# A 64-token recurrent branch: values after the scores instead of before, and the whole step list reordered

## The edit

The 4 steps `V` (values for all 512 tokens) and `hgO` go. In their place, steps `X` multiply the normalised input, by tokens and in three matmuls of high and low parts, with the scores of four heads at a time (half 0 and half 1, eight tiles each), and a B step `vi` multiplies the result with the value columns of the weights. The input is loaded a second time for this. STEPS is rewritten: `C` goes to the start (between the token tiles of the norm), then the convolution tiles, and the decay tiles `f` last, with their chain by pairs of heads. The dt product uses 16 matmuls instead of 24 and the sums over dt 2 instead of 20. ScalarE's Silu replaces a sigmoid and a multiplication on VectorE. The third batch of branch B's norm goes, and the buffers are laid out anew. The core of the diff:

```diff
-STEPS = [("norm",), ("lb",),
-    ("A", "f", 0), ("A", "f", 1), ("B", "q", 0), ("A", "f", 2), ("A", "f", 3), ("hgA", 0), ("B", "q", 1),
...
-    ("A", "V", 0), ("dtc",), ("hgE", 0), ("hgB", 1), ("hgL", 2), ("B", "C", 0), ("hgC", 0), ("hgE", 1), ("hgB", 2), ("hgL", 3),
-    ("A", "V", 1), ("hgC", 1), ("hgE", 2), ("hgB", 3), ("B", "C", 1), ("hgC", 2), ("hgE", 3), ("own",),
-    ("A", "V", 2), ("hgC", 3), ("B", "z", 1), ("own2",), ("T", "C", 0),
-    ("A", "V", 3), ("hgS",), ("B", "z", 2), ("hgP",), ("cconv",), ("B", "z", 3), ("hgO",), ("segin",),
-    ("B", "xq", 0),
-    ("A", "S", 0), ("B", "xq", 1), ("dtL",),
...
-    ("A", "S", 22), ("sT", 6),
-    ("A", "S", 23), ("tailload",), ("sflush",), ("sY", 6), ("ssmn", 1),
-    ("sT", 7), ("T", "ssm", 1), ("B", "brssm", 2), ("sY", 7), ("B", "brssm", 3), ("T", "ssm", 2),
-    ("ssmn", 2), ("B", "brssm", 4), ("B", "brssm", 5), ("T", "mg", 0), ("B", "out", 0), ("T", "mg", 1), ("B", "out", 1),
+STEPS = [("norm",), ("B", "C", 0), ("lb",), ("memTload",),
+    ("A", "S", 0), ("A", "S", 1), ("dt",), ("dtT",), ("A", "S", 2), ("dtg",), ("B", "C", 1), ("dtd",),
+    ("A", "S", 3), ("T", "C", 0), ("B", "z", 0), ("dtc",), ("segin",), ("cconv",), ("A", "S", 4), ("dtL",), ("cact",), ("B", "z", 1),
...
+    ("A", "S", 21), ("xload", 0), ("T", "xa", 0), ("sT", 6), ("B", "brxa", 0),
+    ("A", "S", 22), ("xload", 1), ("sY", 6), ("B", "brxa", 1), ("B", "brssm", 0),
+    ("A", "S", 23), ("csilu", 23), ("B", "brssm", 1),
+    ("A", "f", 0), ("sT", 7), ("B", "q", 0),
+    ("A", "f", 1), ("sY", 7), ("hgA", 0), ("hgL", 0), ("B", "q", 1), ("hgB", 0), ("xhi", 0), ("qsilu",), ("hgE", 0), ("own", 0), ("hgC", 0),
+    ("A", "f", 2), ("T", "q", 0), ("ownload",), ("xlo", 0), ("own2", 0), ("B", "gate", 0), ("ssmq", 1),
+    ("A", "f", 3), ("hgA", 1), ("hgL", 1), ("ssmn", 1), ("hgB", 1), ("hgE", 1), ("own", 1), ("hgC", 1), ("hgS", 0), ("B", "gate", 1), ("xhi", 1),
+    ("gsig", 0), ("gsig", 1),
+    ("A", "f", 4), ("T", "ssm", 1), ("own2", 1), ("xlo", 1), ("B", "og", 0),
+    ("A", "f", 5), ("hgA", 2), ("hgL", 2), ("hgB", 2), ("hgE", 2), ("own", 2), ("hgC", 2), ("hgS", 1), ("B", "brssm", 2), ("xhi", 2), ("xhi", 3),
+    ("A", "f", 6), ("own2", 2), ("xlo", 2), ("xlo", 3), ("B", "brssm", 3),
+    ("A", "f", 7), ("hgA", 3), ("hgL", 3), ("hgS", 2), ("B", "og", 1), ("hgB", 3), ("X", 0, 0), ("hgE", 3), ("X", 0, 1), ("X", 0, 2), ("own", 3), ("hgC", 3), ("own2", 3),
+    ("X", 0, 3), ("X", 0, 4), ("ogsilu",), ("X", 0, 5), ("X", 0, 6), ("hgS", 3), ("X", 0, 7), ("B", "vi", 0), ("hgQ", 0), ("hgN", 0),
+    ("X", 1, 0), ("X", 1, 1), ("X", 1, 2), ("X", 1, 3), ("X", 1, 4), ("X", 1, 5), ("X", 1, 6), ("X", 1, 7), ("T", "hg", 0),
+    ("B", "vi", 1), ("hgQ", 1), ("hgN", 1), ("B", "brhg", 0), ("T", "hg", 1), ("lastload",), ("B", "brhg", 1),
+    ("T", "mg", 0), ("B", "out", 0), ("T", "mg", 1), ("B", "out", 1),
...
-NSLAB_OF = {"f": 1, "S": 1, "V": 2, "wk": 2}
-SSM_BATCH = ((0, 4), (4, 7), (7, 8))
+NSLAB_OF = {"f": 1, "S": 1, "wk": 2}
+SSM_BATCH = ((0, 4), (4, 8))
...
-                if kind == "V":
-                    wait_slab(n)
-                    for i in range(TT):
-                        if i % 2 == 0:
-                            wait(pe, "a_evac", use + i // 2 - 1)
-                        c = slice(i * P, (i + 1) * P)
-                        for k in range(KT):
-                            m, w = n + k // 4, slice(k % 4 * 256, k % 4 * 256 + 256)
-                            if i == 0 and k == KT // 2:
-                                wait_slab(m)
-                            hi, lo = w_hi[ORDER[m] % HI_RING], w_lo[SLOT[m]]
-                            for j, (l, rr) in enumerate(((h_hi, hi), (h_lo, hi), (h_hi, lo))):
-                                ins = mm(bank[(use + i // 2) % 2][:, i % 2 * 256:i % 2 * 256 + 256], l[:, k, c],
-                                         rr[:, w], start=k == 0 and j == 0, stop=k == KT - 1 and j == 2)
-                                if i == TT - 1 and k == KT - 1 and j > 0:
-                                    ins.then_inc(sem("slab_used"), 1)
-                        if i == 1:
-                            ins.then_inc(sem("v_half"), 1)
-                    return
...
+            def scores_by_tokens(half, k):
+                use = A_USE["X", half, k]
+                if k == 0:
+                    pe.wait_ge(sem("ht_lo"), TT)
+                    pe.wait_ge(sem("AT_lo"), 2 * half + 2)
+                wait(pe, "a_evac", use - 1)
+                w, hs = slice(k * P, (k + 1) * P), slice(4 * half, 4 * half + 4)
+                for t in range(TT):
+                    for j, (l, rr) in enumerate(((ht_hi, AT_hi), (ht_hi, AT_lo), (ht_lo, AT_hi))):
+                        last = mm(bank[use % 2][:, 0:4 * OWN], l[:, t, w], rr[:, t, hs, :].rearrange("p h t -> p (h t)"),
+                                  start=t == 0 and j == 0, stop=t == TT - 1 and j == 2)
+                last.then_inc(sem("ax"), 1)
...
+                if kind == "vi":
+                    return [(UNIT["vi", c], sxt[c][:, k, j, :], ("a_evac", A_USE["X", c, KT - 1] + 1), k * P, P, j * P,
+                             k % 2, k < 2, k >= KT - 2) for k in range(KT)]
...
-                    for j, (l, rr) in enumerate(((wdt_hi, h_hi), (wdt_hi, h_lo), (wdt_lo, h_hi))):
-                        last = mm(bank[5][0:H, :], l[:, k, :], rr[:, k, :],
-                                  start=k == 0 and j == 0, stop=k == KT - 1 and j == 2)
+                    for j, rr in enumerate((h_hi, h_lo)):
+                        last = mm(bank[5][0:2 * H, :], wdt_st[:, k, :], rr[:, k, :],
+                                  start=k == 0 and j == 0, stop=k == KT - 1 and j == 1)
...
-                for t in range(TT):
-                    for u in range(t + 1):
-                        mm(bank[6][:, t * H:(t + 1) * H], (lt if u == t else ones)[:], dta_past[:, u, :],
-                           start=u == 0, stop=u == t)
+                now, before = dta_past[:].rearrange("p t h -> p (t h)"), dta_sum[:].rearrange("p t h -> p (t h)")
+                mm(bank[6][:, 0:TT * H], lt[:], now, start=True, stop=False)
+                mm(bank[6][:, 0:TT * H], ones[:], before, start=False, stop=True)
...
+            def hg_scores(i):
+                d, a = banks_of(("hgS", i))
+                b = i % 2
+                pe.wait_ge(sem("own_ready"), i + 1)
+                pe.wait_ge(sem("hg_ki"), i + 1)
+                for q in range(2):
+                    QR, KR, QI, QT = (ot[:, b, n, q, :] for n in range(4))
+                    mm(bank[d][0:OWN, q * OWN:q * OWN + OWN], KR, QR, start=True, stop=True)
+                    mm(bank[d][0:OWN, P + q * OWN:P + q * OWN + OWN], KI[:, b, q, 0:OWN], QI, start=True, stop=True)
+                    for t in range(TT):
+                        last = mm(bank[a][:, t * P + q * OWN:t * P + q * OWN + OWN], KI[:, b, q, t * P:(t + 1) * P], QT,
+                                  start=True, stop=True)
...
-            def hg_output():
-                pe.wait_ge(sem("AT_act"), 4)
-                pe.wait_ge(sem("AT_dve"), 1)
-                pe.wait_ge(sem("a_evac"), A_USE["V", 3] + 2)
-                for h in range(GROUPS):
-                    for t in range(TT):
-                        last = mm(bank[6 + h // 4][0:OWN, (h % 4) * P:(h % 4 + 1) * P], AT[:, t, h, :],
-                                  V[:, t, h * P:(h + 1) * P], start=t == 0, stop=t == TT - 1)
-                last.then_inc(sem("small"), 1)
...
+            def norm_weights():
+                pe.wait_ge(sem("pre_in"), 16)
+                for half in range(2):
+                    mm(bank[half][:], ones[0:1, :], pre_row[:, 512 * half:512 * half + 512], start=True, stop=True).then_inc(sem("pre_ps"), 1)
             def norm_transposes():
+                norm_weights()
                 for t in range(TT):
-                    pe.wait_ge(sem("xn"), t + 1)
+                    pe.wait_ge(sem("xn"), 2 * t + 2)
                     if t >= 2:
                         pe.wait_ge(sem("h_lo"), 2 * t - 2)
                     for k in range(KT):
                         last = nc.tensor.transpose(bank[4 + 2 * (t % 2) + k // 4][:, k % 4 * P:(k % 4 + 1) * P],
-                                                   xn[t % 2][:, k * P:(k + 1) * P], ident[:])
+                                                   h_tok[:, t, k * P:(k + 1) * P], ident[:])
                     last.then_inc(sem("x_T"), 1)
+                    if t:
+                        own_tokens("C", 0, (t - 1,))
+                own_tokens("C", 0, (TT - 1,))
...
+            def conv_silu(j):
                 act.wait_ge(sem("conv"), j + 1)
-                wait(act, "xmul", j)
-                sigmoid(xsig[:], cv[j // 3 % 2][:, j % 3, :]).then_inc(sem("xsig"), 1)
...
+            def token_high_part(t):
+                if t == 0:
+                    wait_small(act, ("sY", GROUPS - 1))
+                act.wait_ge(sem(f"xt_in{t}"), 16)
```

(176 more changed lines are left out.)

491 lines of the change are left out of this document (230 added, 261 removed), and 37 rows, old and new, of the table STEPS.

## The program it belongs to

```python
def layer(x, mem, ...):                       # x: (512, 1024) float32
    h = rmsnorm(x, norm_mix_pre)
    hq, hf, hi, hog, sz, sxbc, sdt, xq, gate_logits = split(h @ w_in)
    y_hg  = hgrn2_mixer(hq, hf, hi, hog, ...)     # branch A, 8 heads of 128
    y_ssm = mamba2_mixer(sz, sxbc, sdt, ...)      # branch B, causal conv, 8 groups
    y_xa  = memory_cross_attention(xq, rmsnorm(mem), w_mem_kv)
    g = sigmoid(gate_logits)
    merged = g[0]*(y_hg @ w_br_hg) + g[1]*(y_ssm @ w_br_ssm) + g[2]*(y_xa @ w_br_xa)
    x = x + rmsnorm(merged @ w_out)
    g, u = split(rmsnorm(x) @ w_ffn_up)
    return x + rmsnorm((silu(g) * u) @ w_ffn_down)

def hgrn2_mixer(q, f_logit, i, og, ...):
    q = silu(q); f = lb + (1 - lb) * sigmoid(f_logit); k = 1 - f; v = i
    # chunks of 32 tokens; state over all earlier tokens. Written as one sum:
    # o[t] = sum over s <= t of A[t, s] * v[s], A from q, k and products of f
    o = o * rsqrt(mean(o * o) + EPS) * gn_w
    return o * silu(og)

def mamba2_mixer(z, xbc, dt, ...):
    xbc = silu(causal_conv4(xbc) + conv_b)        # 4096 channels
    ...                                           # scores, decays, own tokens' rows
    y = y * silu(z); y = y * rsqrt(mean(y * y by group) + EPS) * norm_w
```

## The kernel as it stood

| | |
|---|---|
| time, median of 3 runs (lowest to highest) | 574.54 us (573.33 to 575.58) |
| the profiled execution's own time | 576.37 us |
| its span on the slowest core (of 564.3 to 574.6) | 574.6 us |
| PE busy | 524.7 us (91%) |
| PEld, DVE, ACT, POOL busy | 336.9, 296.8, 191.6, 96.1 us |
| the chain that ended last: PE, DVE, issue, ACT, DMA | 83%, 8%, 3%, 3%, 2% |
| DMA mean rate | 225 GB/s, 129.22 MB |

### One profiled run, no edit

The page is one execution under the profiler, slowest core; times in us unless marked ns, Lnnn a source line. Parts: engine busy times, 40 slices in busy tenths (PEclk is TensorE's granted clock), DMA queues, the critical chain, the costliest instruction groups (busy, mean ns, idle before and its releaser), DMA issues.

```text
span 574.6 us, 7174 instructions; the slowest of 8 cores (564.3 to 574.6 us)
## 1 busy us (share of the span) xinstructions
PE 524.7 (91%) x2688; PEld 336.9 (59%) x2688; DVE 296.8 (52%) x488; ACT 191.6 (33%) x337; POOL 96.1 (17%) x60
## 2 busy tenths in 40 slices
PE   1799999999999999998999999999999566599995
PEld 1676657876796855766656867864667422233331
DVE  1811135471215355697756838866788653324431
ACT  3532215323401624442355352423222310322221
POOL 2033113303300231331113330112131000000000
PEclk9999999798999999999999989999899777789988
DMA  8967568346355797745888261187999799999970
GB/s 199 330 230 211 191 213 250 119 147 212 92 196 165 235 311 220 259 150 177 254 273 271 81 217 64 50 250 231 313 338 339 198 328 327 330 275 335 336 260 18
DMA packets 35714, 129.22 MB, mean 225 GB/s; under 512 B 4256, under 2 KB 4512, under 8 KB 35424
## 3 DMA queue, kind: packets, MB, share of 16 engines
q1 hardware_dynamic: 35152, 125.88, 68.1%
q10 hardware_dynamic: 528, 2.88, 1.8%
HBM read 128.48 MB, written 0.26 MB: 224 GB/s over the span
## 4 chain that ended last, share of the span: by engine, by line
PE 83%; DVE 8%; issue 3%; ACT 3%; DMA 2%; POOL 1%; SPq 0%; DVEq 0%; ACTq 0%
PE bank L629 31%; PE bank L580 30%; PE bank L563 8%; DMA x_seen<-in_x 2%; DVE cv L1187 2%; PE bank L637 2%; PE bank L782 1%; PE bank L799 1%; PE bank L744 1%; PE bank L755 1%; PE bank L690 1%; PE bank L758 1%; POOL w_lo L528 1%; PE bank L765 1%; PE bank L735 1%
## 5 line engine op out<-in xcount | busy, mean ns | idle before, releaser
L528 POOL TENSOR_TENSOR w_lo<-raw,w_hi 128x1024 fp32r<-128x1024 f32 x38 | 93.1, 2455 | 337.9 <-ACT w_hi L834 337.9
L580 PE MATMUL bank<-h_hi,w_hi 128*128 128x512 f32 (+1 forms) x264 | 106.3, 403 | 2.3 <-issue 2.3
L580 PE MATMUL bank<-h_lo,w_hi 128*128 128x512 f32 (+1 forms) x264 | 103.2, 391 | 0.0
L580 PE MATMUL bank<-h_hi,w_lo 128*128 128x512 f32 (+1 forms) x264 | 103.0, 390 | 0.0
L885 ACT ACTIVATE btmp<-bank 64x512 f32<-64x512 f32 x51 | 29.9, 593 | 143.1 <-PE bank L629 142.8
L629 PE MATMUL bank<-raw,own_st 128*64 128x512 f32 (+1 forms) x288 | 76.5, 615 | 0.0
L1187 DVE SCALAR_TENSOR_TENSOR cv<-xpad,cols,cv 128x512 f32<-128x512 f32 x72 | 70.1, 973 | 2.5
L580 PEld LDWEIGHTS bank<-h_hi,w_hi 128*128 128x128 f32 x264 | 51.4, 195 | 27.4 <-issue 17.3
L580 PEld LDWEIGHTS bank<-h_hi,w_lo 128*128 128x128 f32 x264 | 51.3, 194 | 10.1
L580 PEld LDWEIGHTS bank<-h_lo,w_hi 128*128 128x128 f32 x264 | 51.4, 195 | 8.9
L869 ACT ACTIVATE xpad<-bank 128x512 f32<-128x512 f32 x24 | 14.4, 598 | 102.0 <-PE bank L580 102.0
(11 more groups left out here) (271 smaller groups left out, 640.7 us busy)
## 6 DMA issues: line engine op xcount, KB each, us to landing
raw<-in_stream SPq DMA_DIRECT2D x234, 512.0 KB, 8.0
x_seen<-in_x SPq DMA_DIRECT2D x4, 512.0 KB, 10.4
memT<-in_memT ACTq DMA_DIRECT2D x1, 1024.0 KB, 7.4
mem<-in_mem ACTq DMA_DIRECT2D x1, 1024.0 KB, 9.5
pre_bc<-in_pre SPq DMA_DIRECT2D x1, 512.0 KB, 8.7
x_tok<-in_x_own ACTq DMA_DIRECT2D x1, 256.0 KB, 7.0
post_bc<-in_post ACTq DMA_DIRECT2D x1, 256.0 KB, 9.6
fpost_bc<-in_fpost ACTq DMA_DIRECT2D x1, 256.0 KB, 11.7
```

The costliest lines, as they stand in the source:

```text
L528: g.tensor_tensor(w_lo[SLOT[n]][:], raw[SLOT[n]][:], w_hi[ORDER[n] % HI_RING][:].bitcast(F32), ALU.subtract).then_inc(sem("lo_pool"), 1)
L580: last = mm(bank[use % 2][:, c], l[:, w], rr[:, k, c], start=k == 0 and j == 0, stop=k == KT - 1 and j == 2)
```

## Measured

Faster: a run takes 7.7% less time than it did.

The changed kernel takes 530.94 us (median of 9 runs) against 574.88 us (10 runs), a ratio of 0.9228 with a 95% interval of 0.9203 to 0.9253: 44 us faster. The prediction said 520 us with a range of 508 to 534; the time lies in the range, 11 us above the likeliest value. Here and in the experiments, the ratios, and the times given for the experiments, leave out executions in which one die ran at a lower clock and more than 1% longer than the other; here that is one of the nine, 571.0 us.

What follows compares the result with a forecast made beforehand. TensorE, busy 91% of the span, was taken to bound the kernel: 574.5 - 46 - 6 - 2 - 5 + 3 = 518.5 us, leaned to 520 us for clock and DMA; range 508 to 534.

Steps and rivals of the forecast that it cites:

- TensorE bounds the kernel, so what leaves its queue shortens it one for one: Whole kernel: TensorE is busy 91% of the span, so work leaving its queue shortens the kernel nearly one for one.
- The values go from 112.4 + 7.2 us to 56.2 + 17.5 us, 45.9 us less: Branch A's values: old values and scores times values replaced by steps X and the weights step, 45.9 us less.
- The dt product and its sums lose 6 us: dt product and sums: 8 matmuls of 512 columns and 18 of 32 go, about 6 us less.
- C in the waits of the start: 2 us gained: Kernel start: 8 C matmuls fill the wait for the norm, but their slabs go first; 2 us gained, not 5.6.
- The decay tiles cover some of branch B's end, a shorter chain ahead of the merge: 5 us gained: End of branch B and merge: decay tiles cover some of 15 us without matmuls, branch A's norm chain shortens; 5 us gained.
- slow case: Decay chain and few buffers before X starve TensorE 1.7 us at each of 32 tiles, clock 0.86: about 578 us; held unlikely.
- A denser TensorE may be granted a lower clock: Whole kernel: denser TensorE work may lower its clock; with the last slabs near DMA's limit, a lean from 518.5 to 520 us.
- The chain of scores, split and X makes TensorE wait 3 us: At the new X steps: the chain of scores, split and X may make TensorE wait some 3 us.

## Looking back

### Why the total was right and its parts were not

The main cause of the 44 us, in two parts. First, the values of branch A are computed by fewer matmuls: 384 plus the product with the scores held TensorE for 49.61 + 7.15 us, the 192 matmuls of scores by tokens and the product with the weights hold it for 24.01 + 7.43 us, 25.3 us less. With half of the old 384 left out and nothing else changed, the old kernel took 545.4 instead of 566.0 us, which shows that this time comes off the kernel's end nearly one for one. Second, TensorE waits less, 35.9 instead of 49.9 us in the profiled executions, because the new order hides the chains of branch B's end behind the decay tiles and fills waits at the start. With those chains put back straight behind the last convolution tile, the changed kernel took 541.5 instead of 525.0 us.

The spans of the two profiles differ by 47.3 us: 33.3 us less busy and 14.0 us less idle. Of the 33.3 us, the new way to the values makes 25.3 us. Some 5.6 us are the remaining B steps, whose matmuls are the same in number and shape and whose mean granted clock was 0.963 instead of 0.942 on the cores compared; the small rest is the sum of several terms of both signs. The experiments do not divide the total in this way: on the chip where the changed kernel and the one with the exposed chains were run, the whole change brings 40.0 us (565.0 to 525.0), and 25.3 + 16.5 us come near it, but moving half of `C` back costs another 5 to 7 us, and the kernel with the exposed chains idles more (53.4 us) than the kernel before (49.9 us, on the other chip). The second load of the input, the Silu and the new buffers were not varied alone.

- **"TensorE bounds the kernel, so what leaves its queue shortens it one for one": right, nearly.** 192 matmuls fewer took about 23.2 us from its busy time and 20.6 us from the kernel; 192 more added 22.7 us and 19.5 us.
- **"The values go from 112.4 + 7.2 us to 56.2 + 17.5 us, 45.9 us less": wrong in size, by 20.6 us.** This is the step that failed. For the 128x256 matmuls I took the sum of three rows that overlap one another, 0.293 us each, but the next one starts 0.12 to 0.13 us after the last. A sum would have warned: the values and the matmuls of the decay and convolution tiles alone add up to 112.4 + 312.5 = 425 us, and all groups to more than the 524.7 us that the engine is busy. For the product with the weights I multiplied a count with a mean duration, 64 x 0.273 = 17.5 us, although the very row that I took the duration from has 64 records busy for 7.2 us, which is what I had used for the old product. Its 64 products are moreover 128 records in the trace, of 0.274 us each, and yet it costs 7.4 us. Its neighbouring products go to different halves of the output partitions, those of the old product all to one; that this lets them run together fits the two figures but was not tested alone.
- **"The dt product and its sums lose 6 us": too large.** From the busy times of their lines in the two traces the dt product goes from 5.7 to 3.8 us and the sums from 2.7 to 0.9 us, 3.7 us in all. The count behind it was mixed up too: the 20 of the old sums are records of 10 products, and the 2 of the new ones are products, 4 records. The two new products that spread the norm's weights take 3.8 us, which I had left out, though they lie in time in which TensorE waited anyway.
- **"C in the waits of the start: 2 us gained": right in kind, too small.** With the first half of C moved behind the first convolution tile the kernel was some 5 to 7 us slower on the six cores that kept their clock; the kernel's time, set by two cores at a lower clock, was 11.7 us more. The 5.6 us for its 8 products were a count with a mean duration again: they are 16 records and took 2.95 + 1.88 + 3.60 = 8.4 us.
- **"The decay tiles cover some of branch B's end, a shorter chain ahead of the merge: 5 us gained": right in kind, too small.** All changes of the waits together, 2 + 5 - 3 = 4 us in the forecast, measured 14.0 us. Exposing branch B's end in the new kernel costs 16.5 us: 11.1 us more waits and 4.8 us more busy time, most of it beside these waits, where the granted clock was 0.79 instead of 1.00 over 40 us and 0.50 at its lowest. That waits also cost through the clock was in the prediction only in its unlikely slow case.
- **"A denser TensorE may be granted a lower clock": the mean went the other way.** The denser kernel had the higher clock, 0.958 to 0.973 by core against 0.933 to 0.960 before. The Trainium skill ("Perfetto Trace Analysis", "Matmul Optimizations") advises matmuls in batches back to back because the engine scales its power with its use; the exposed stretch, at 0.79, agrees. But waits are not the only thing that lowers the clock: in the kernel before it was 0.83 from 100 to 130 us on the profiled core, with TensorE busy for all of the 30 us. What set that is open; on another chip the changed kernel kept 1.00 from 100 to 200 us with TensorE 99% busy.
- **"The chain of scores, split and X makes TensorE wait 3 us": about right in size.** TensorE waited 2.2 us at X, for the evacuation of the tile before and not for scores or split. The slow case, 578 us with TensorE starved for 1.7 us at each tile and a clock of 0.86, did not come.

The total came out because two errors of opposite sign nearly met, and that was luck. From the queue 45.9 + 6 = 51.9 us were to go, and 33.3 us went: 18.6 us too much, in the main the price of the matmuls. From the waits 4 us were to go, and 14.0 us went: 10.0 us too little. The right number does not vouch for its terms.

### What to carry to other kernels

Price a matmul by the distance to the next start, or by the busy time of its line alone in a stretch, never by count times the mean duration of its group; if the groups of an engine add up to more than the engine is busy, they overlap. When work can be reordered, put a product that needs nothing new behind every chain over other engines: here waits of several us in a row cost their own length and then again part of it, as the matmuls behind them ran at a lower clock. A product of three, scores times (input times weights), was cheaper here in the order that keeps the few own rows small, (scores times input) times weights, even though the input had to be loaded a second time.

### What the runs showed of the hardware that I had not expected

- The cost of one matmul of 128x256 in a dense row is 0.12 us, at a duration of 0.28 us in the same records.
- 64 float32 products of 128 columns by 64, placed in turn on both halves of the output partitions, took 7.4 us in all, 0.12 us each; 32 of 128 columns on one half (the old scores times values) took 7.15 us, 0.22 us each.
- The granted clock fell to 0.50 inside a wait of 3.52 us and stayed there for 17 us, through another wait of 6.59 us. The 32 matmuls of 128x512 behind it took 9.49 us, where 16 at full clock took 3.65 us.
- The granted clock was 0.83 on the mean of 30 us in which one core's TensorE did not wait at all, and 0.83 to 1.00 on the eight cores of that chip in the same stretch.
- The same kernel before took 574.9 us on one chip and 565.0 and 566.0 us on two others, with the clock of its cores at 0.933 to 0.960 on the first and 0.953 to 0.968 on the second. The change's ratio was 0.9228 on the first and 0.9286 on the second.
